# A row slot's load issued behind three gate slots' loads in a hybrid decoder layer on eight cores

### Which function is being tuned?

```python
hn = rmsnorm(h, norm_mix_g)                       # h: 16 meta tokens + 1024 tokens, 1024 wide
qa, ka, va, qb, kb, vb, ga, gb = split(hn @ w_in) # 8 x 1024 columns
oa = softmax attention of qa,ka,va (two heads, the second times lambda), then rmsnorm
ob = stick-breaking attention of qb,kb,vb         # exp of a reversed cumulative sum
merged = sigmoid(ga) * (oa @ w_out_a) + sigmoid(gb) * (ob @ w_out_b)
h = h + merged @ w_out
hm = rmsnorm(h, norm_mlp_g)
h = h + square(relu(hm @ w_up)) @ w_down
return rmsnorm(h, norm_final_g)                   # all in float32, without the meta tokens
```

### What does the change do?

The row slots of the second group are numbers 4 and 5. Before, both are issued ahead of all gate slots from `FIRST_GATE + 7` on. After, number 4 is issued there, then gate slots `FIRST_GATE + 7` to `+ 9`, then row slot 5, then the other gate slots. The waits ahead of each load are as they were.

```diff
         load_w(FIRST_GATE + 4)
         sp.wait_ge(scored, 3 * len(HEADS) * UNITS)
         load_row_slot(1)
-        for n in EARLY_ROWS[1]:
-            load_row_slot(n)
-        for n in range(FIRST_GATE + 7, N_SLOTS):
+        load_row_slot(EARLY_ROWS[1][0])
+        for n in range(FIRST_GATE + 7, FIRST_GATE + 10):
+            load_w(n)
+        load_row_slot(EARLY_ROWS[1][1])
+        for n in range(FIRST_GATE + 10, N_SLOTS):
             load_w(n)
         for n in EARLY_ROWS[2]:
             load_row_slot(n)
```

### What did one profiled run look like?

How to read it: one execution, slowest core, us unless ns; L and a number is a source line. 1 busy time by engine, 2 the same in 40 slices (tenths; PEclk the granted TensorE clock), 3 DMA queues, 4 the chain that set the end, 5 groups by cost and what they waited for, 6 DMA issues and landing times.

```text
span 681.8 us, 11427 instructions; the slowest of 8 cores (678.2 to 681.8 us)
## 1 busy us (share of the span) xinstructions
PE 659.1 (97%) x4504; PEld 625.2 (92%) x4504; DVE 505.8 (74%) x724; ACT 392.8 (58%) x608; POOL 90.7 (13%) x94
## 2 busy tenths in 40 slices
PE   3999999999999999999999999999999999999995
PEld 2999989999999999999999999999998777788884
DVE  4878887666756776576577567665797899998975
ACT  5664744554545546355555545454566886787762
POOL 2220010042014101400510141033000000000000
PEclk9999999999999999999999999999999999999998
DMA  8842223013202300230151033113459899999991
GB/s 255 284 147 73 62 63 117 9 32 111 107 1 80 108 32 19 75 124 2 40 147 33 1 83 104 32 32 84 162 165 343 274 315 321 323 306 319 328 300 63
DMA packets 41270, 93.38 MB, mean 137 GB/s; under 512 B 4720, under 2 KB 18032, under 8 KB 39680
## 3 DMA queue, kind: packets, MB, share of 16 engines
q1 hardware_dynamic: 41120, 92.56, 43.5%
q10 hardware_dynamic: 96, 0.09, 0.0%
HBM read 87.85 MB, written 0.52 MB: 130 GB/s over the span
## 4 chain that ended last, share of the span: by engine, by line
PE 73%; issue 19%; DMA 2%; DVE 2%; ACT 1%; POOL 1%; SPq 0%; POOLq 0%; ACTq 0%; DVEq 0%
PE banks L592 9%; PE banks L591 9%; PE banks L593 9%; PE banks L571 8%; PE banks L570 8%; PE banks L572 8%; PE banks L649 3%; PE banks L672 2%; PE banks L631 2%; PE banks L630 2%; PE banks L543 1%; PE banks L544 1%; PE banks L545 1%; DMA w_raw<-in_w_units 1%; PE banks L667 1%
## 5 line engine op out<-in xcount | busy, mean ns | idle before, releaser
L591 PE MATMUL banks<-w_lo,hn_hi 128*128 128x256 f32 (+1 forms) x520 | 147.5, 284 | 0.0
L592 PE MATMUL banks<-w_hi,hn_lo 128*128 128x256 f32 (+1 forms) x520 | 147.0, 283 | 0.0
L593 PE MATMUL banks<-w_hi,hn_hi 128*128 128x256 f32 (+1 forms) x520 | 146.9, 283 | 0.0
L570 PE MATMUL banks<-hn_hi,w_lo 128*128 128x344 f32 (+1 forms) x384 | 124.9, 325 | 0.0
L571 PE MATMUL banks<-hn_lo,w_hi 128*128 128x344 f32 (+1 forms) x384 | 123.2, 321 | 0.0
L572 PE MATMUL banks<-hn_hi,w_hi 128*128 128x344 f32 (+1 forms) x384 | 122.9, 320 | 0.0
L593 PEld LDWEIGHTS banks<-w_hi,hn_hi 128*128 128x128 f32 (+1 forms) x520 | 97.6, 188 | 0.5
L592 PEld LDWEIGHTS banks<-w_hi,hn_lo 128*128 128x128 f32 (+1 forms) x520 | 97.3, 187 | 0.4
L591 PEld LDWEIGHTS banks<-w_lo,hn_hi 128*128 128x128 f32 (+1 forms) x520 | 97.3, 187 | 0.5
L1042 DVE TENSOR_TENSOR w_lo<-w_raw,w_hi 128x1024 fp32r<-128x1024 f32 x56 | 69.4, 1241 | 6.7 <-ACT w_hi L725 6.4
L570 PEld LDWEIGHTS banks<-hn_hi,w_lo 128*128 128x128 f32 x384 | 72.3, 188 | 0.0
(11 more groups left out here) (240 smaller groups left out, 1444.3 us busy)
## 6 DMA issues: line engine op xcount, KB each, us to landing
hn_raw<-in_w_rows SPq DMA_DIRECT2D x31, 1024.0 KB, 12.3
w_raw<-in_w_units SPq DMA_DIRECT2D x58, 512.0 KB, 5.1
f_raw<-in_w_rows SPq DMA_DIRECT2D x10, 1024.0 KB, 12.7
att<-in_x SPq DMA_DIRECT2D x6, 512.0 KB, 11.6
rope<-rope SPq DMA_DIRECT2D x62, 43.0 KB, 1.9
first_raw<-in_w_rows SPq DMA_DIRECT2D x2, 1024.0 KB, 8.7
rope<-in_w_units SPq DMA_DIRECT2D x3, 512.0 KB, 5.0
mask<-in_w_units SPq DMA_DIRECT2D x3, 512.0 KB, 7.6
```

Source lines behind the costliest of these rows:

```text
L570: pe.matmul(out, lo(slot, k, P), x_hi, start=(k == 0), stop=False)
L591: pe.matmul(out, x_hi, lo(slot, k % 4, 2 * P), start=(k == 0), stop=False)
L592: pe.matmul(out, x_lo, hi(slot, k % 4, 2 * P), start=False, stop=False)
L593: mm = pe.matmul(out, x_hi, hi(slot, k % 4, 2 * P), start=False, stop=(k == KT - 1))
```

### How long did it take before?

| what | value |
|---|---|
| median of 3 runs | 684.78 us (683.39 to 699.84) |
| the profiled execution, its time | 683.65 us |
| its span on the slowest core (core 3) | 681.8 us |
| spans of the eight cores | 678.2 to 681.8 us |
| TensorE busy | 659.1 us, 97% of the span |
| VectorE, ScalarE busy | 505.8 us, 392.8 us |
| moved by the queues | 93.38 MB, mean 137 GB/s |
| chain that ended last | TensorE 73%, issue 19%, DMA 2%, VectorE 2% |

### What did the forecast say?

The prediction took TensorE to bound the kernel where the change acts; removing its 0.43 us wait, perhaps 0.6 us with refill, and adding nothing on any engine gave 683.9 us, half a microsecond below before, range 682.2 to 686.4.

### Faster or slower?

The edit hardly moved the run time (+0.22%).

The kernel became slower by a fifth of a per cent: 685.46 us median of 20 runs against 684.44 us of 20 runs of the kernel before, a ratio of 1.0022 with a 95% interval of 1.0013 to 1.0030, which is 1.5 us.

What follows compares the result with a forecast made beforehand.

Steps and rivals of the forecast that it cites:

- The sum itself: Whole kernel: the level of the middle of the runs before less half a microsecond, given as 683.9 us.
- one wait of 0.43 us: TensorE before L672: its only loss behind the two busy 6 us stretches; predicted to go, perhaps 0.6 us with pipeline refill.
- ScalarE's wait of 2.30 us for gate slot 7: ScalarE standing until gate slot 7 landed, which made TensorE's release late; predicted to go entirely.
- That slot was to land near 521.6 us: Gate slot 7, issued at 516.97 us: a 1.05 MB row slot less ahead, 3.0 us of transfer, shortens its landing.
- The row slot itself, said to be in time for the next stage: Row slot 5: issued near 520.5 us instead of 507, landing by 532 us; ScalarE takes it up only at 549.18 us.
- The later gate slots have the same bytes ahead of them as before, and so gain nothing: Gate slots behind the moved row slot: their landings put at no gain, because the bytes ahead are equal.
- The sentence on the other side: Queues dry before 516.97 us, gate slots up to 2 us late, TensorE waits in each next product: 686.5 us; no own chance.

### Why was the prediction wrong?

The prediction was 683.9 us, half a microsecond faster than before, in a range of 682.2 to 686.4 us. The measured 685.46 us lies in the range, but on the other side: the change costs 1.5 us (ratio 1.0022, interval 1.0013 to 1.0030). The sum itself did not come out either: half a microsecond less than the median that the prediction had, 684.78 us of three runs, is 684.3 us and not 683.9 us.

**Main cause.** SyncE issues nothing for 11 us ahead of the load of `FIRST_GATE + 7` (gate slot 7 of 0 to 15, 512 KB), because that load waits until a buffer is split. Before, row slots 4 and 5 of 1 MB each were issued just ahead of that pause, behind row slot 1. The change leaves row slot 4 there and issues row slot 5 behind gate slot 9. When gate slot 7 is issued, 2.2 us behind the first gate matmul, 0.4 MB of the loads issued are still to be moved in the mean of the cores, where before it was 1.4 MB. From 0 to 8 us behind the first gate matmul the queues then move 2.17 MB instead of 2.67 MB, and what is lost there is not made up: gate slot 10 lands at 16.1 us instead of 13.8 us, TensorE waits for it and the ones behind it, and the stretch of the gate products grows from 27.3 us to 29.7 us. With all loads in their old order and only row slot 5 issued 10 us later, so that the pause falls ahead of it, the queues moved 2.09 MB, gate slot 10 landed at 16.5 us and the kernel took 1.0069 of before: it is the gap left by the missing megabyte, and not the new order, that costs.

**What held.** TensorE was said to be busy throughout but for one wait of 0.43 us, whose cause was ScalarE's wait of 2.30 us for gate slot 7. That slot was to land near 521.6 us of the old trace, 6.9 us behind the first gate matmul, without a wait of ScalarE. It landed at 6.4 us in the mean (9.1 us before), and at 6.7 us on core 3, whose trace the prediction had read; the wait is gone. The row slot itself, said to be in time for the next stage, is: with it put behind all gate slots the kernel took 0.9998 of before.

**The step that failed.** "The later gate slots have the same bytes ahead of them as before, and so gain nothing" put their change at zero. It takes a slot's landing for the bytes ahead of it divided by a rate, which needs a rate that stays as it was when a megabyte is taken from the queues. The bytes were equal, and the landing was 2.3 us later. By bytes alone the loss is (2.67 - 2.17) MB at about 310 GB/s, or 1.6 us; the windows from 8 to 16 us move another 0.1 MB less (2.53 MB against 2.65 MB), 0.4 us, and the rest of the 2.3 us is not accounted for. Up to 2 us nothing is missing; from 2 to 4 us it is 0.15 MB, and from 4 to 8 us 0.37 MB, when gate slots 7 and 8 had been issued and, from 5.7 us on, gate slot 9 and row slot 5 too. The same low rate was seen with about 2 MB waiting, when row slot 5 was only issued late (264 and 266 GB/s from 4 to 8 us, against 338 and 350 GB/s before). So the gap costs more than the time in which the queues are nearly empty, and why the rate comes back so slowly is not shown.

**The sentence on the other side** had this mechanism: queues that run dry ahead of gate slot 7, the slots behind up to 2 us late, TensorE waiting, 686.5 us. The prediction gave no reason for taking it as the less likely case. Its direction was right, and two of its parts were not. The queues had not run dry when gate slot 7 was issued: row slot 4 lands 1.0 to 3.4 us behind that issue on the eight cores, and gate slots 7 to 9 land earlier than before; only those from 10 on are late. Here the queues needed new work before the old had landed: with row slot 5 issued 0.4 us behind gate slot 7, they moved only 2.21 MB and the kernel took 1.0029 of before. Nor did the gap look like idle queues: on the slowest core of the changed kernel the DMA share stayed at 0.86 to 1.07 while the rate fell to 221 to 246 GB/s.

**Why 1.5 us.** The stretch of the gate products is 2.4 us longer in the mean of the cores, in one execution of each kernel. That execution of the changed kernel also reached its first gate matmul 0.5 us earlier (512.9 us against 513.4 us); whether this comes of the change is not shown. The mean core's span grew by 2.1 us, from 679.8 us to 681.9 us. The metric is the slowest core, and its span grew by 1.4 us, from 681.8 us to 683.2 us. Behind the gate products almost nothing changed, 139.1 us and 139.3 us to the end. How much of a longer stretch reaches the metric also varies: with row slot 5 behind one gate slot the stretch was shorter (28.9 us) than after the change (29.7 us), and the ratio was 1.0029 (1.0018 to 1.0039) beside 1.0022 (1.0013 to 1.0030), which the intervals do not tell apart.

The Trainium skill, in "DMA: Bandwidth & Descriptors", section "Anatomy of one DMA — SWDGE (gpsimd) path", says that a semaphore wait happens on the issuing sequencer before dispatch and that the DMA engines only consume their queues. The traces agree: what sits behind SyncE's 11 us pause isn't in the queues, and with row slot 5 moved behind the pause in the old order 0.58 MB less was moved (2.09 MB against 2.67 MB).

### What carries over to other kernels?

Where one engine issues all loads in program order and stops on a buffer wait, as SyncE does here, large transfers issued ahead of the stop are what feeds the queues during it. Moving one behind the stop changes no bytes but opens a gap, and here the loads behind inherited the lost time. Before a load is moved for the sake of its neighbours, put the bytes still under way beside the length of the next pause of the issuing engine, and read GB/s in short windows, not the DMA share. If a load must give way, put it behind all the loads that are needed sooner: here the row slot behind all gate slots cost nothing (0.9998), behind one or three it cost 0.2 to 0.3%.

### What did the runs show of the hardware?

- The DMA share of a window does not tell whether the queues are well supplied: on the slowest cores 325 to 381 GB/s went with 0.93 to 1.08 before, and 221 and 227 GB/s with 1.07 and 0.86 after the change.
- Filling a queue again took time: with both row slots held back behind three gate slots, the queues of the slowest core moved 49 GB/s in a window of 2 us although 512 KB had been issued 0.2 us into it and 512 KB more 1.3 us into it, and 281 GB/s only in the next. With row slot 5 alone issued late, about 2 MB were waiting from 4 us on, and the mean of the cores stayed at 264 to 276 GB/s until 10 us (338 to 350 GB/s before).
- A wait of TensorE can cost twice, and its length alone does not tell whether it will. On the slowest core after the change, TensorE waited 1.88 us at 534.3 us, and its granted clock was then 0.58 and 0.57 for two windows of 2 us, with 512-column matmuls 0.43 us apart, where they are 0.23 us apart at the full clock. At that rate the 4 us cost 4 x (1 - 0.575) = 1.7 us more, by my estimate. The two windows and the one behind them (PEclk is the third number from the end):

```profile
534.89:536.89 2.00, 2.00 (x9) 1.61 (x8) 1.89 (x3) 2.00 (x3) 0.00 (x0) 0.58 0.95 319
536.89:538.89 2.00, 2.00 (x7) 1.56 (x6) 1.49 (x2) 1.04 (x2) 0.00 (x0) 0.57 1.04 346
538.89:540.89 2.00, 2.00 (x12) 1.70 (x11) 1.56 (x2) 2.00 (x3) 0.00 (x0) 1.00 1.02 350
```

  Core 1 of the same execution waited longer, 1.92 us and soon after 0.74 us, and kept the full clock. With row slot 5 alone issued late, one core was granted 0.57 behind a wait of 2.40 us, and two kept 1.00 behind waits of 2.46 and 2.78 us. What decides between them is not shown. With both row slots held back, seven cores waited 3.3 to 5.8 us and were granted 0.50, the lower of the two levels (1.2 GHz), in at least one window behind the wait; the eighth waited 2.74 us and kept 1.00.
